# A two-block float32 model on one core: another order of work in the mixer, and routing to experts computed from the raw residual

## What was changed

In the mixer the two LayerNorms no longer compute a reciprocal of 128x256: the sums of squares are turned so that each token is a partition, root and reciprocal are taken on 128x2, and two small matmuls (`spread`) bring the factor back to all partitions. The mean is subtracted in one operation from PSUM, the shift `slb` is added on ScalarE, and `center`, `sgu_norm`, `sgu_mix` and `sgu_add` stand elsewhere in the walk. Ahead of the experts, `norm(m, EPS2, "whole")` becomes `expert_norm`: the logits are matmuls of the raw residual `h` with router weights that already hold the gain, interleaved with the sums of squares, and the factor of each token is applied to the 8 logits. The turned tokens are `h` times a diagonal of gains, plus a matmul of the token's root with the shift, scaled for each token as they leave PSUM. The diagonals and rows are made by `route_prep` during the last mixdown. The placement of expert 0 is made inside `route`, and the table of experts behind the gather and the turn. The first three deep weight transfers no longer wait for the table. In the constants, `offset` is larger by one. In new slot layouts the scratch tiles reuse `work` and `sml`.

```diff
@@ -349,25 +349,26 @@
                 ln = At(u, n, 0)
                 one("pool", l, 0)
                 do["sums"](ln, 2 * l + 1, vv)
+                do["center"](ln, 2 * l + 1, vv)
                 one("pool", l, 1)
-                do["center"](ln, 2 * l + 1, vv)
                 one("cgate", l, 0)
-                do["squares"](ln, 2 * l + 1, vv)
-                do["sgu_norm"](l)
+                do["squares"](ln, 2 * l + 1)
                 one("cval", l, 0)
                 glu_done = n
                 do["pool_mix"](l)
                 one("cgate", l, 1)
+                do["spread"](ln, 2 * l + 1)
                 do["conv"](glu_done, l, 0)
-                do["sgu_turn"](l)
                 one("cval", l, 1)
                 glu_done = n
+                do["sgu_norm"](l)
+                one("cgate", l, 2)
+                do["sgu_turn"](l)
+                do["conv"](glu_done, l, 1)
                 do["sgu_mix"](l)
-                one("cgate", l, 2)
-                do["conv"](glu_done, l, 1)
-                do["sgu_add"](l)
                 one("cval", l, 2)
                 do["conv"](n, l, 2)
+                do["sgu_add"](l)
                 do["conv_last"](l)
                 for b in range(CB):
                     one("su", l, b)
@@ -376,18 +377,22 @@
                     if k == 0:
                         ln = At(u, n, 0)
                         do["sums"](ln, 2 * l + 2, cv)
+                        do["center"](ln, 2 * l + 2, cv)
                         n += 1
                     if k == 1:
-                        do["center"](ln, 2 * l + 2, cv)
-                        do["squares"](ln, 2 * l + 2, cv)
-                        do["conv_norm"](l)
+                        do["squares"](ln, 2 * l + 2)
+                    if k == 2:
+                        do["spread"](ln, 2 * l + 2)
+                        do["conv_norm"](ln, l)
+                    if k == 5 and l == DEPTH - 1:
+                        do["route_prep"](n)
                 do["residual"](u, 48 * l + 16)
...
-            do["norm"](m, EPS2, "whole")
+            do["expert_norm"](m, n)
             m += 1
...
             do["route"](n)
-            do["place"](0)
             do["gather"](0)
             do["turn_place"](0)
             do["turn_copy"](0)
+            do["table"]()
             turns = eng.value_load(itab[0:1, 14:15], min_val=NEXP - 1, max_val=NEXP - 1 + MORE)
...
+            sp.wait_ge(s["ssq_ready"], 4 * DEPTH + 1)
+            for k in range(PAIRS, DPAIRS):
+                sp.wait_ge(s["lo_ready"], DENSE - DEEP + 2 * k + 2)
+                load_deep(k - PAIRS, w_hbm[DENSE // 2 + k])
             sp.wait_ge(s["tab_ready"], 1)
             turns = sp.value_load(itab[0:1, 14:15], min_val=NEXP - 1, max_val=NEXP - 1 + MORE)
 
             def load_pass(q, own):
-                for k in range(PAIRS, DPAIRS):
-                    src = w_hbm[own * (GU // 2) + (DENSE // 2 + k)]
-                    used = sp.snap(GU * q + (DENSE - DEEP + 2 * k + 2))
-                    sp.wait_ge(s["lo_ready"], used)
-                    load_deep(k - PAIRS, src)
...
+                for k in range(PAIRS, DPAIRS):
+                    src = w_hbm[following * (GU // 2) + (DENSE // 2 + k)]
+                    used = sp.snap(GU * q + (GU + DENSE - DEEP + 2 * k + 2))
+                    sp.wait_ge(s["lo_ready"], used)
+                    load_deep(k - PAIRS, src)
...
-            def squares(at, count, src):
+            def squares(at, count):
                 pe.wait_ge(s["csq_ready"], count)
                 for b in range(CB):
-                    last = mm(layer_bank(at, count)[:, 1, :], cols("ones"), sq3[:, b, :], start=b == 0, stop=b == CB - 1)
+                    for c in range(2):
+                        w = slice(HALF * c, HALF * c + HALF)
+                        last = mm(layer_bank(at, count)[:, 1, w], sq3[:, b, w], cols("ones"),
+                                  start=b == 0 and c == 0, stop=b == CB - 1, skip_group_check=True)
                 last.then_inc(s["cssq_ready"], 1)
+
+            def spread(at, count):
+                pe.wait_ge(s["cinv_ready"], count)
+                for c in range(2):
+                    last = mm(layer_bank(at, count)[:, 0, HALF * c:HALF * c + HALF],
+                              inverse[:, c:c + 1].to_broadcast([P, P]), cols("ident"), start=True, stop=True)
+                last.then_inc(s["cscale_ready"], 1)
...
+            def route_prep(n):
+                pe.wait_ge(s["prep_ready"], 1)
+                pe.wait_ge(s["psum_free"], n)
+                mm(wide(spare(n, 2))[:, 0:64], cols("ones"), route_shift, start=True, stop=True)
+                for k in range(KB):
+                    last = mm(wide(spare(n, k // 4))[:, P * (k % 4):P * (k % 4) + P],
+                              shift(2 * DEPTH + 4, k).to_broadcast([P, P]), cols("ident"), start=True, stop=True)
+                last.then_inc(s["srow_ready"], 1)
+
+            def expert_norm(m, n):
+                def logits(q):
+                    pe.wait_ge(s["h_ready"], 4 * (m - 1) + q + 1)
+                    for k in (2 * q, 2 * q + 1):
+                        for c in range(2):
+                            last = mm(bank[spare(n, 3)][:, 0, 8 * c:8 * c + 8], h[:, k, HALF * c:HALF * c + HALF],
+                                      route_gain[:, 8 * k:8 * k + 8], start=k == 0 and c == 0, stop=k == KB - 1,
+                                      skip_group_check=True)
+                    return last
+
+                def squares(q):
+                    pe.wait_ge(s["sq_ready"], 4 * m + q + 1)
+                    for k in (2 * q, 2 * q + 1):
+                        for c in range(2):
+                            last = mm(bank[0][:, 0, HALF * c:HALF * c + HALF], nf[:, k, HALF * c:HALF * c + HALF],
+                                      cols("ones"), start=k == 0 and c == 0, stop=k == KB - 1, skip_group_check=True)
+                    return last
+
+                for q in range(3):
+                    logits(q)
+                    squares(q)
+                squares(3).then_inc(s["ssq_ready"], 1)
+                logits(3).then_inc(s["logit_ready"], 1)
+
             def route(n):
-                pe.wait_ge(s["n_ready"], KB * 8)
-                pe.wait_ge(s["psum_free"], n)
+                pe.wait_ge(s["srowv_ready"], 2)
+                turned = (1, 2, 3, spare(n, 0))
                 for c in range(2):
                     for k in range(KB):
-                        last = mm(bank[7][:, 0, 8 * c:8 * c + 8], nf[:, k, HALF * c:HALF * c + HALF],
-                                  col("rw", 8 * k, 8), start=k == 0, stop=k == KB - 1)
-                last.then_inc(s["logit_ready"], 1)
-
-                for c in range(2):
-                    for k in range(KB):
-                        last = nc.tensor.transpose(wide(2 * c + k // 4)[:, P * (k % 4):P * (k % 4) + P],
-                                                   nf[:, k, HALF * c:HALF * c + HALF], cols("ident"))
-                        if k % 4 == 3:
-                            last.then_inc(s["xt_ready"], 1)
+                        mm(wide(turned[2 * c + k // 4])[:, P * (k % 4):P * (k % 4) + P], h[:, k, HALF * c:HALF * c + HALF],
+                           gain_diag[:, k, :], start=k % 4 == 0, stop=False, skip_group_check=True)
 
                 pe.wait_ge(s["sel_ready"], 1)
                 sel, triu, ones = sml[:, 11, 0:16], col("triu", 0, P), cols("ones")
-                o = bank[7][:, 1, :]
+                o = bank[spare(n, 3)][:, 1, :]
                 mm(o[:, 0:8], triu, sel[:, 0:8], start=True, stop=True)
                 mm(o[:, 8:16], ones, sel[:, 0:8], start=True, stop=False)
                 mm(o[:, 8:16], triu, sel[:, 8:16], start=False, stop=True)
                 mm(o[:, 16:24], ones, sel[:, 0:8], start=True, stop=False)
                 mm(o[:, 16:24], ones, sel[:, 8:16], start=False, stop=True).then_inc(s["count_ready"], 1)
+                pe.wait_ge(s["diagr_ready"], 1)
+                for b in range(4):
+                    mm(wide(turned[b]), root_diag[:, b // 2, :], shift_row[:, b % 2, :], start=False, stop=True,
+                       skip_group_check=True).then_inc(s["xt_ready"], 1)
                 pe.wait_ge(s["xtl_ready"], 4)
+
+            def table():
                 pe.wait_ge(s["tab_ready"], 1)
...
-            def squares(at, count, src):
+            def squares(at, count):
                 act.wait_ge(s["cssq_ready"], count)
-                A(row1, layer_bank(at, count)[:, 1, :], ACT.Sqrt, scale=1.0 / (CB * P), bias=epsilon(EPS2)).then_inc(s["croot_ready"], 1)
+                A(root[:, :], layer_bank(at, count)[:, 1, 0:T:HALF], ACT.Sqrt, scale=1.0 / (CB * P),
+                  bias=epsilon(EPS2)).then_inc(s["croot_ready"], 1)
+
+            def sgu_norm(l):
+                for b in range(CB):
+                    act.wait_ge(s["vg_ready"], CB * l + b + 1)
```

(182 more changed lines are left out.)

45 lines of the change are left out of this document (18 added, 27 removed).

## The computation

```python
def second_block(x, c, ...):
    cond = jax.nn.silu(c)
    for l in range(DEPTH):                                   # DEPTH = 2, x: 256 tokens x 1024
        shift_m, scale_m, gate_m, shift_f, scale_f, gate_f = jnp.split((cond @ ada_w[l] + ada_b[l])[:, None, :], 6, -1)
        h = rms_norm_2(x, mix_norm_g[l]) * (1.0 + scale_m) + shift_m
        proj = h @ w_in[l]
        p_pool, p_conv, p_sgu = jnp.split(proj, [POOL_WIDTH, POOL_WIDTH + 2 * CONV_WIDTH_2], axis=-1)
        out_a = multiscale_pool(p_pool, pool_w[l], pool_scale[l])
        out_b = conformer_conv(p_conv, conv_w[l], conv_b[l], conv_ln_g[l], conv_ln_b[l])  # 31 taps, LayerNorm, silu
        out_c = spatial_gating(p_sgu, sgu_ln_g[l], sgu_ln_b[l], sgu_w[l], sgu_b[l])       # LayerNorm(v), mix positions
        x = x + gate_m * (jnp.concatenate([out_a, out_b, out_c], axis=-1) @ w_out[l])
        h = rms_norm_2(x, ffn_norm_g[l]) * (1.0 + scale_f) + shift_f
        y = swiglu(h, ...) if l % 2 == 0 else moe_swiglu(h, router_w[0], router_b[0], ...)
        x = x + gate_f * y
    return rms_norm_2(x, final_norm_g)

def moe_swiglu(h, router_w, router_b, w_gate, w_up, w_down):
    logits = jnp.einsum('bsd,de->bse', h, router_w) + router_b                # 8 experts
    top_vals, top_idx = lax.top_k(logits, TOP_K)                              # TOP_K = 2
    top_w = jax.nn.softmax(top_vals, axis=-1)
    combine = jnp.sum(jax.nn.one_hot(top_idx, N_EXPERTS) * top_w[..., None], axis=-2)
    y = jnp.zeros_like(h)
    for e in range(N_EXPERTS):
        y = y + combine[..., e:e + 1] * swiglu(h, w_gate[e], w_up[e], w_down[e])
    return y
```

## Where the time went without the edit

| | |
|---|---|
| time, median of 3 runs | 2338.17 us (2336.81 to 2338.54) |
| span of the profiled execution | 2337.3 us (it is one execution of its own, not the median) |
| TensorE (PE) busy | 2260.4 us, 97% |
| VectorE (DVE) busy | 1923.4 us, 82% |
| ScalarE (ACT) busy | 1494.8 us, 64% |
| chain that ended last, by engine | PE 86%, DVE 7%, ACT 5%, issue 2% |
| the 22nd slice after the first (1285 to 1344 us) | PE busy seven tenths, PE clock seven tenths |

### Profiler output for the unedited kernel

The page is one execution under the profiler, slowest core; times in us unless marked ns, Lnnn a source line. Parts: engine busy times, 40 slices in busy tenths (PEclk is TensorE's granted clock), DMA queues, the critical chain, the costliest instruction groups (busy, mean ns, idle before and its releaser), DMA issues.

```text
span 2337.3 us, 42489 instructions
## 1 busy us (share of the span) xinstructions
PE 2260.4 (97%) x14630; PEld 2058.7 (88%) x14630; DVE 1923.4 (82%) x2725; ACT 1494.8 (64%) x2041; POOL 51.5 (2%) x101
## 2 busy tenths in 40 slices
PE   9999999998999998999999799999999999999998
PEld 8889999997999997999988688888888888888886
DVE  6676799767769987877678598989898999999896
ACT  6666555666555556454454387777877777777775
POOL 0000010000001100011000000000000000000000
PEclk9999999999999999999999799999999999999999
DMA  6334687433457852368642299998989898989894
GB/s 249 135 127 172 224 297 283 157 145 127 145 187 292 300 216 103 117 252 306 243 144 91 117 365 353 354 371 339 377 331 379 330 389 328 381 327 381 336 374 181
DMA packets 90511, 603.31 MB, mean 258 GB/s; under 512 B 10048, under 2 KB 10176, under 8 KB 23616
## 3 DMA queue, kind: packets, MB, share of 16 engines
q1 hardware_dynamic: 76464, 551.37, 62.2%
q0 software_dynamic: 13968, 50.86, 6.4%
HBM read 601.14 MB, written 1.05 MB: 258 GB/s over the span
## 4 chain that ended last, share of the span: by engine, by line
PE 86%; DVE 7%; ACT 5%; issue 2%; DVEq 0%; ACTq 0%
PE bank L811 13%; PE bank L813 13%; PE bank L812 13%; PE bank L563 13%; PE bank L564 12%; PE bank L565 12%; DVE area L1450 2%; ACT whi L908 2%; DVE wlo L1191 2%; PE bank L631 2%; PE bank L820 1%; ACT work L974 1%; PE bank L859 1%; PE bank L577 1%; ACT work L983 1%
## 5 line engine op out<-in xcount | busy, mean ns | idle before, releaser
L1191 DVE TENSOR_TENSOR wlo<-raw,whi 128x1024 fp32r<-128x1024 f32 x706 | 841.5, 1221 | 175.4 <-ACT whi L908 174.0
L908 ACT CAST whi<-raw 128x1024 fp32r<-128x1024 f32 x706 | 729.3, 1050 | 85.1 <-PE bank L813 61.8
L563 PE MATMUL bank<-nhi,whi 128*128 128x256 f32 x1936 | 558.7, 289 | 0.0
L564 PE MATMUL bank<-nhi,wlo 128*128 128x256 f32 x1936 | 552.7, 285 | 0.0
L565 PE MATMUL bank<-nlo,whi 128*128 128x256 f32 x1936 | 552.4, 285 | 0.0
L811 PE MATMUL bank<-whi,mhi 128*128 128x512 f32 x1344 | 530.1, 394 | 2.4 <-DVE mlo L1605 1.4
L813 PE MATMUL bank<-whi,mlo 128*128 128x512 f32 x1344 | 524.5, 390 | 0.0
L812 PE MATMUL bank<-wlo,mhi 128*128 128x512 f32 x1344 | 523.6, 390 | 0.0
L1191 DVE TENSOR_TENSOR wlo<-area,whi 128x1024 fp32r<-128x1024 f32 x336 | 391.0, 1219 | 3.6 <-ACT whi L908 3.6
L563 PEld LDWEIGHTS bank<-nhi,whi 128*128 128x128 f32 x1936 | 376.4, 194 | 7.2 <-issue 6.1
L564 PEld LDWEIGHTS bank<-nhi,wlo 128*128 128x128 f32 x1936 | 376.6, 195 | 0.4
(11 more groups left out here) (271 smaller groups left out, 1990.6 us busy)
## 6 DMA issues: line engine op xcount, KB each, us to landing
raw<-weights SPq DMA_DIRECT2D x353, 1024.0 KB, 5.8
area<-weights SPq DMA_DIRECT2D x168, 1024.0 KB, 7.1
area<-ada POOLq DMA_DIRECT2D x96, 512.0 KB, 4.5
par<-params SPq DMA_DIRECT2D x1, 2690.0 KB, 17.7
h<-x_t SPq DMA_DIRECT2D x4, 256.0 KB, 4.5
out_t<-area SPq DMA_DIRECT2D x4, 256.0 KB, 2.3
cond<-cond_rows POOLq DMA_DIRECT2D x1, 512.0 KB, 4.6
par<-params SPq DMA_DIRECT2D x1, 169.0 KB, 3.5
```

The costliest lines, as they stand in the source:

```text
L563: mm(out, whi[:, slot, w], xh, start=start, stop=False, skip_group_check=True)
L564: mm(out, wlo[:, slot, w], xh, start=False, stop=False, skip_group_check=True)
L908: copy(whi[:, at.slot, :], src).then_inc(s["hi_ready"], 1)
L1191: TT(wlo[:, at.slot, :], at.source()[0], whi[:, at.slot, :].bitcast(F32), SUB).then_inc(s["lo_ready"], 1)
```

## Timing with the edit

| | before | after |
|---|---|---|
| time, median | 2338.22 us (2336.81 to 2338.54, 4 runs) | 2317.30 us (2315.90 to 2318.93, 4 runs) |
| span of the profiled execution | 2337.3 us | 2317.2 us |
| last down product ends, first expert product starts | 1297.0 and 1336.5 us | 1287.5 and 1314.7 us |

What follows compares the result with a forecast made beforehand. The prediction took TensorE to bound the kernel, except for a serial chain of waits before the experts and VectorE in two mixers. 14.5 + 7 - 2 = 19.5 us gave about 2319, set at 2320 us, 8 in 10 between 2310 and 2331.

Steps and rivals of the forecast that it cites:

- the routing stage: Last down product to first expert product: expert products start near 1322 instead of 1336.5, minus 14.5 us.
- The pass of VectorE over the residual leaves the path, and TensorE stays busy: Routing stage: logits fill the removed pass's time, TensorE is busy from 1297 on, and the gather starts at 1313.7 us.
- The clock stays at 2.4 GHz: Routing stage: TensorE at 2.4 GHz from 1297 on, logits 3.5 us (half of 6.99), gather from 1313.7 to 1317.2.
- The way to a slower kernel that the prediction named: Narrow logits lose the clock, routing gains about 1 us, mixers lose some 3 each: 2343 us; chance of slower 0.02.
- Placement ahead of the table: Routing stage: gather from 1313.7 to 1317.2, then copies, table and value load behind it, 4.8 us.
- The mixers give 3.5 us each: Two mixers: reciprocal (1.75), idle time (2.3) and shift (0.9) leave VectorE's chain, partly taken back; 3.5 us a layer, minus 7.
- The preparation costs 2 us: Last mixdown, bound by TensorE: the new preparation adds about 2 us of matmuls.
- The lead at the first expert product reaches the end: From the first expert product on: the sum of 19.5 us counts in full toward about 2319 us.

## Review

### Why the prediction was right, and where its terms were off

The forecast was 2320 us, in 8 of 10 cases between 2310 and 2331, from minus 14.5 for the routing stage, minus 7 for the mixers and plus 2 for the preparation. Measured were 2317.3 us: 20.9 us less, ratio 0.9911 (0.9895 to 0.9927). In the traces the routing stage gives minus 12.4, the mixers minus 11.2 and the preparation plus 2.0; another 0.3 us lies in the first block, which did not change. Together that is 21.9 at the first expert product, of which 20.1 reach the end. Two terms were mis-sized in opposite directions, the mixers by 4.2 us and the routing stage by 2.1, and that they partly cancel is luck: the mechanisms were right, but that the total came within 3 us of 2320 says little of its terms.

The main cause of the gain is that two stretches in which the engines waited for one another became shorter, and TensorE's own work did not. TensorE's idle time fell from 15.7 to 5.9 us in the routing stage and from 6.9 to 2.0 in the second mixer, while its busy time over the whole kernel is 2260.4 us before and 2259.6 after. The routing stage gives somewhat more than half of the gain and the mixers the rest. With the mixer's part alone the kernel took 2329.55 us, 8.8 less than before, and its routing stage stayed at 39.52 us; the other part is then worth 12.2.

- *The pass of VectorE over the residual leaves the path, and TensorE stays busy.* Right, almost to the tenth. From the last down product on, squares and logits took 7.05 us (forecast 7.1), turning 3.67 (3.6), counts 1.0 (1.1), the shift matmuls 3.55 (3.4), the last copy and rest 1.5 (1.5). The gather started 16.8 us into the stage; the forecast had 16.7.
- *The clock stays at 2.4 GHz.* Right until the gather, wrong from there. The granted clock was 1.00 until 1306 us, where before the change it had been 0.50 in logits, turning and gather. But it fell 1.7 us into the gather, which took 5.55 us where 3.5 was forecast, and it stayed low until 1320, over the first 11 expert matmuls (0.43 us instead of 0.23 each; before the change 7 of them). This is the 2.1 us by which the routing term fell short. TensorE had waited 1.56 us ahead of the gather. When that wait and the later one were filled with matmuls whose results nobody reads, the gather took 3.79 us, the clock stayed at 1.00, and the kernel took 2314.48 us, 2.8 less. But the size of this term is partly chance: with the same routing steps behind mixers in the old order the gather took 3.81 us without any filling and the stage 25.4 us, 0.4 from the forecast 25.0. The low clock at the start of the experts came in every kernel with these waits unfilled. The way to a slower kernel that the prediction named, that 8-column logits let the clock fall, did not happen here: it was 1.00 through all the logits, which are interleaved with the wider sums of squares. It is not ruled out for logits in one block. In the kernel before with its waits filled, the clock fell to 0.50 for 3.4 us right behind 3.7 us of unbroken 8-column logits, just as the transposes began, with TensorE busy 4.47 of 4.60 us.
- *How much of the routing stage was clock.* In the kernel before, with nothing removed and TensorE's waits filled in the same way, logits took 3.75 us instead of 6.99, the gather 3.53 instead of 7.06, and the whole kernel 2333.16 us, 5.2 less (ratio 0.9978, 0.9968 to 0.9987); its routing stage took 33.05 us instead of 39.53. So a part of what the new routing stage gives is the clock that it holds by having work in the old gaps, and not the work that it drops. By the Trainium skill, "TensorE: Matmul & The Clock Gate", section "HAM oscillation — how this bites in real kernels", TensorE's clock goes back to half rate when it is left waiting between bursts, so that the next burst starts slow; the trace before agrees, where the gather behind a wait of 7.8 us took twice as long as with the wait filled.
- *Placement ahead of the table.* Right. With table and placement put back ahead of the gather the changed kernel took 2322.96 us, 5.7 more: the stage grew by 3.4 us, and the whole gather ran at 1.2 GHz (7.06 us).
- *The mixers give 3.5 us each.* The term that was sized worst: 5.6 us each in the changed kernel (the first took 107.39 us instead of 112.97; the second was 3.6 us shorter with the 2.0 of preparation in it), and 4.7 each with the mixer's part alone. The prediction added up the reciprocal (1.75 us), the idle time ahead of it (2.3) and the shift (0.9), which is 4.95, and then took 1.5 off for new waits and for TensorE's own work. These did not come: TensorE's waits in the second mixer fell from 6.9 to 2.0 us, with none at `spread`. Besides, the mean's operation (0.42) left VectorE too, and the new order let it do pooling and splits of weights while ScalarE squared and took the root. With the reciprocals wide again in the new order the kernel took 2321.18 us, 3.9 more than the changed one, and its mixers were 3.1 us longer together; about 8 of the 11.2 us remained. VectorE's idle time ahead of the two reciprocals of a mixer was 0.6 us instead of 4.9. So the order, with the operations moved off VectorE, carries the larger part. How these 8 us divide between the two was not measured, since the order could not be undone without harm: the narrow form in the old order took 2330.96 us, 13.7 more, because TensorE waited 2.8 us for the reciprocal at `spread` and ran at half clock for 3.4 us behind its waits. Order and narrow form are one change.
- *The preparation costs 2 us.* Right: its matmuls took 2.0 us in a mixdown that TensorE bounds, and the second mixer, which has them, saved 2.0 us less than the first (3.6 against 5.6).
- *The lead at the first expert product reaches the end.* Nearly: 21.9 us there, 21.1 at the last turn of a placement (2207.2 and 2186.1 us), 20.1 at the end. Four more expert matmuls at the low clock account for 0.8 of it. In the tail the granted clock was 0.86 and 0.78 in stretches in which it had been 1.00 and 0.82 before. Why it fell earlier there was not tested.

### What to carry to other kernels

In a serial stage between two dense ones, price each TensorE step at both clock levels and look at what TensorE does just ahead of it: moving independent matmuls into a wait can pay twice, once for their own time and once for the clock of what follows, and even matmuls that nobody reads can pay (5.2 us here, and 2.8 in the changed kernel). Compare stages from their own start, not by where they end: of the 11.75 us by which one kernel's last down product came earlier, 3.2 lay in code that no edit had touched. A narrow form of a reduction that adds a matmul behind another engine's step is only worth its place in the order: put unrelated units of the in-order engine between the steps of the chain, or it costs more than the wide operation that it replaces. Where a table is only needed from the second item on, do the first item without it.

### What the runs showed of the hardware that was not expected

A wait of 1.56 us, after more than 15 us in which TensorE had been busy at 1.00, was followed by a fall of the granted clock at 1306.1 us, 1.7 us after the work had begun again, and the clock stayed low until 1320 us, over a later wait of 4.3 us. So a fall can come in the middle of dense work. Where it comes is not fixed by the steps: in three kernels with the same routing steps it came 18.6, 17.9 and 23.4 us behind the last down product, twice in the gather and once only in the wait behind it, and the stage took 27.15, 27.7 and 25.4 us. With both waits filled it did not come there at all.

Nor does a fall need a wait as long as that. In the kernel before with its waits filled, the clock went to 0.50 for 3.4 us behind 3.7 us of 8-column matmuls. TensorE was busy 4.47 of the 4.60 us around the fall, and 6.98 of the 7.70 us ahead of the 8-column matmuls. Whether these or the transposes that had just begun let the clock fall was not tested.

The first block, whose code is the same in all kernels here, ended up to 3.2 us apart in the traces (the second block's first norm starts between 877.5 and 880.7 us). A difference of 2 or 3 us at one point of two traces is therefore no measure of an edit ahead of it.

A reciprocal of 128x256 took 1752 ns on VectorE, where an addition of the same size took 420; of 128x2 it took 162.
